# Group norm and gate per chunk of 128 tokens, and a mixed order of the attention units, in a hybrid decoder layer

## The edit

Group norm and gate of chunk c are done inside the weave, in the steps of chunk c + 1, with tokens on the partitions: the output is turned (four transposes), centred, squared, scaled by an inverse root that three Newton steps on VectorE give, turned back (four transposes) and gated. The samples are done in chunk 2 and at the start of chunk 3. For the last chunk the same work stands after the weave, between the splits and the first matmuls of the output projection, which begin with the four attention tiles. Each chunk now has two attention units of each query tile, in the order 3, 3, 2, 1, 2, 1, 0, 0. For that the mixed output is set to zero first and the compressed branch is added to it instead of being copied. The removed functions of VectorE stand in the kernel above.

```diff
+        sq_flat = sq[:, :, :].rearrange("p i n -> p (i n)")
+        y_rows, y_work = sq_flat[:, T:2 * T], XR[:, 12, 0:T]
+        y_mean, y_var, y_root, y_step = (st[:, 32 + 8 * i:40 + 8 * i] for i in range(4))
+        Y_OF = [(slice(0, P), slice(c * P, (c + 1) * P), P) for c in range(QT)] + [(slice(0, NB), slice(T, NT), NB)]
+        SAMPLES = QT
...
+        UNITS = [(qt, r, v) for r in range(R) for qt, v in ((3, 0), (3, 1), (2, 0), (1, 0), (2, 1), (1, 1), (0, 0), (0, 1))]
...
-            units = [(qt, r, v) for qt in range(QT) for r in range(R) for v in range(2)]
+            units = UNITS
...
+            def y_turned(c):
+                eng.wait_ge(*at(f"ys{c}"))
+                ps = open_(f"yt{c}", 3)
                 for f in range(4):
-                    turn_(ps[:, f * NB:(f + 1) * NB], ydt[:, f * P:(f + 1) * P], NB)\
-                        .then_inc(pe.done, pe.tick(*(["yd"] if f == 3 else ())))
+                    turn_(ps[:, f * P:(f + 1) * P], oT[:, 4 + f, c * P:(c + 1) * P], P)\
+                        .then_inc(pe.done, pe.tick(f"yt{c}"))
+            def y_back(c, at_bank):
+                rows, cols, n = Y_OF[c]
+                eng.wait_ge(*at(f"yn{c}"))
+                ps = open_(f"yb{c}", at_bank)
+                for f in range(4):
+                    turn_(ps[:, f * n:(f + 1) * n], y_rows[rows, f * P:(f + 1) * P], n)\
+                        .then_inc(pe.done, pe.tick(f"yb{c}"))
+            def y_gate(c, at_bank):
+                _, cols, n = Y_OF[c]
+                eng.wait_ge(*at("g2w"))
+                ps = open_(f"yg{c}", at_bank)
+                for f in range(4):
+                    mm(ps[:, f * n:(f + 1) * n], g2w[:, f * P:(f + 1) * P], XR[:, 13, 1 + cols.start:1 + cols.stop], start=True, stop=True)\
+                        .then_inc(pe.done, pe.tick(f"yg{c}"))
...
+                    if c and s == 0:
+                        if c == QT - 1:
+                            y_back(SAMPLES, 3)
+                            y_gate(SAMPLES, 2)
+                        y_turned(c - 1)
+                    if c and s == 4:
+                        y_gate(c - 1, 7)
+                        y_back(c - 1, 3)
...
-                    if i == 28:
-                        sample_output()
+            y_turned(QT - 1)
...
+            y_gate(QT - 1, 7)
...
-            eng.wait_ge(*at("yall"))
-            for f in range(5):
...
+            eng.wait_ge(*at(("lo", ("wo", 0))))
+            _, w1_, w2_ = split_parts(("wo", 0))
+            w1_, w2_ = (w.rearrange("p (k n) -> p k n", n=256) for w in (w1_, w2_))
+            pss = {(j, h): open_(f"wo{j}h{h}", 2 * j + h if j == 0 else 4 + h) for j in range(2) for h in range(2)}
+            def first_of_wo(j, h, ks):
+                lo, hi = HALFS[h]
+                for k in ks:
+                    eng.wait_ge(*at(f"olo{k}"))
+                    for i, (w, x) in enumerate(((w1_, o_hi), (w1_, o_lo), (w2_, o_hi))):
+                        last = k == KD - 1 and i == 2
+                        names = [f"wo{j}h{h}"] if last else []
+                        if last and j == 1 and h == 1:
+                            names.append(("used", ("wo", 0)))
+                        mm(pss[j, h][:, 0:hi - lo], w[:, k, j * P:(j + 1) * P], x[:, k, lo:hi], start=(k == 0 and i == 0), stop=last)\
+                            .then_inc(pe.done, pe.tick(*names))
+            first_of_wo(0, 0, range(4))
+            y_back(QT - 1, 6)
             pe.end("rwkv")
-            pe.stage("ffn")
-            for c in range(4):
+            first_of_wo(0, 1, range(4))
+            for h in range(2):
+                first_of_wo(1, h, range(4))
+            for j in range(2):
+                for h in range(2):
+                    first_of_wo(j, h, range(4, KD))
+            for c in range(1, 4):
                 eng.wait_ge(*at(("lo", ("wo", c))))
                 for j in range(2):
-                    dense(f"wo{2 * c + j}", ("wo", c), j, o_hi, o_lo, used=(j == 1), wait=None if c or j else "olo")
+                    dense(f"wo{2 * c + j}", ("wo", c), j, o_hi, o_lo, used=(j == 1))
...
+            def y_squares(c):
+                rows = Y_OF[c][0]
+                eng.wait_ge(*at(f"yc{c}"))
+                eng.activation(y_work[rows, :], y_rows[rows, :], ACT.Square)\
+                    .then_inc(ac.done, ac.tick(f"ysq{c}"))
...
+                    if s == 0 and c:
+                        y_squares(c - 1)
+                    if c == 2 and s == 5:
+                        y_squares(SAMPLES)
...
-            eng.wait_ge(*at(f"mixed{QT - 1}"))
+            eng.wait_ge(*at("mixed"))
             eng.wait_ge(*at("wkt"))
+            hi_of_input("o", lambda k: "wkt", tiles=[0, 1])
+            y_squares(QT - 1)
             hi_of_chunk(("wo", 0))
-            hi_of_input("o", lambda k: "wkt", tiles=range(4))
-            for f in range(4):
...
+            hi_of_input("o", lambda k: "wkt", tiles=[2, 3])
+            hi_of_chunk(("wo", 1))
             ac.end("rwkv")
             ac.stage("ffn")
-            hi_of_input("o", lambda k: f"yf{k - 4}", tiles=[6, 7])
+            hi_of_input("o", lambda k: f"yf{k - 4}", tiles=range(4, KD))
...
-                cp(oT[:, 0:R, qt * P:(qt + 1) * P], bank(f"ob{qt}").rearrange("p (r n) -> p r n", r=R))\
+                mixed = oT[:, 0:R, qt * P:(qt + 1) * P]
+                tt(mixed, mixed, bank(f"ob{qt}").rearrange("p (r n) -> p r n", r=R), ALU.add)\
...
+            def y_centred(c):
+                rows = Y_OF[c][0]
+                eng.wait_ge(*at("ydt" if c == SAMPLES else f"yt{c}"))
+                y = ydt if c == SAMPLES else bank(f"yt{c}")
+                heads = y.rearrange("p (h d) -> p h d", d=HD)
+                eng.tensor_reduce(y_mean[rows, :], heads, AX.X, ALU.add)\
+                    .then_inc(v_.done, v_.tick())
+                eng.wait_ge(*v_.latest())
+                ts(y_mean[rows, :], y_mean[rows, :], 1.0 / HD, None, ALU.mult)\
+                    .then_inc(v_.done, v_.tick())
+                eng.wait_ge(*v_.latest())
+                tt(y_rows[rows, :].rearrange("p (h d) -> p h d", d=HD), heads, y_mean[rows, :].unsqueeze(2).to_broadcast([rows.stop, NH, HD]), ALU.subtract)\
+                    .then_inc(v_.done, v_.tick(f"yc{c}", "yd" if c == SAMPLES else ("free", f"yt{c}")))
+            def y_variance(c):
+                rows = Y_OF[c][0]
+                eng.wait_ge(*at(f"ysq{c}"))
+                eng.tensor_reduce(y_var[rows, :], y_work[rows, :].rearrange("p (h d) -> p h d", d=HD), AX.X, ALU.add)\
+                    .then_inc(v_.done, v_.tick())
+                eng.wait_ge(*v_.latest())
+                ts(y_var[rows, :], y_var[rows, :], 1.0 / HD, GN_EPS, ALU.mult, ALU.add)\
+                    .then_inc(v_.done, v_.tick())
+                eng.wait_ge(*v_.latest())
+                ts(y_root[rows, :].bitcast(I32), y_var[rows, :].bitcast(I32), -0.5, 1597463007.0, ALU.mult, ALU.add)\
+                    .then_inc(v_.done, v_.tick())
+            def y_scaled(c):
+                rows = Y_OF[c][0]
+                eng.wait_ge(*v_.latest())
+                for _ in range(3):
+                    tt(y_step[rows, :], y_root[rows, :], y_root[rows, :], ALU.mult)\
+                        .then_inc(v_.done, v_.tick())
+                    eng.wait_ge(*v_.latest())
+                    stt(out=y_step[rows, :], in0=y_step[rows, :], scalar=-0.5, in1=y_var[rows, :], op0=ALU.mult, op1=ALU.mult)\
+                        .then_inc(v_.done, v_.tick())
+                    eng.wait_ge(*v_.latest())
+                    stt(out=y_root[rows, :], in0=y_step[rows, :], scalar=1.5, in1=y_root[rows, :], op0=ALU.add, op1=ALU.mult)\
+                        .then_inc(v_.done, v_.tick())
+                    eng.wait_ge(*v_.latest())
+                y = y_rows[rows, :].rearrange("p (h d) -> p h d", d=HD)
+                tt(y, y, y_root[rows, :].unsqueeze(2).to_broadcast([rows.stop, NH, HD]), ALU.mult)\
+                    .then_inc(v_.done, v_.tick(f"yn{c}"))
+            def y_gated(c):
+                _, cols, n = Y_OF[c]
+                work = y_work[:, 0:4 * n].rearrange("p (f n) -> p f n", f=4)
+                eng.wait_ge(*at(f"yb{c}"))
+                for f in range(4):
+                    stt(out=work[:, f, :], in0=bank(f"yb{c}")[:, f * n:(f + 1) * n], scalar=col("ln_w", f), in1=XR[:, 8 + f, 1 + cols.start:1 + cols.stop], op0=ALU.mult, op1=ALU.add)\
+                        .then_inc(v_.done, v_.tick(*([("free", f"yb{c}")] if f == 3 else [])))
+                eng.wait_ge(*v_.latest())
+                eng.wait_ge(*at(f"yg{c}"))
+                tt(oT[:, 4:8, cols], bank(f"yg{c}")[:, 0:4 * n].rearrange("p (f n) -> p f n", f=4), work, ALU.mult)\
+                    .then_inc(v_.done, v_.tick(("free", f"yg{c}"), *([f"yf{f}" for f in range(4)] if c == QT - 1 else [])))
...
-                cp(XR[:, 8 + f, 1:1 + NT], XR[:, 4 + f, 1:1 + NT])\
-                    .then_inc(v_.done, v_.tick())
```

(112 more changed lines are left out.)

## The program it belongs to

```python
def rwkv_mixer(xr, shift0, wkv0, lp):
    ...
    gate = jax.nn.sigmoid(gd) @ lp['g2']
    ...
    S, y = lax.scan(step, wkv0.astype(jnp.float32),
                    (tmaj(r_h), tmaj(heads(decay)), tmaj(k_h), tmaj(v_h), tmaj(-kk), tmaj(kk * a_h)))
    y = jnp.moveaxis(y, 0, 1)
    mu = jnp.mean(y, axis=-1, keepdims=True)
    var = jnp.mean(jnp.square(y - mu), axis=-1, keepdims=True)
    y = ((y - mu) * lax.rsqrt(var + GN_EPS)).reshape(B, T, RW) * lp['ln_w'] + lp['ln_b']
    bonus = jnp.sum(r_h * k_h * lp['r_k'], axis=-1, keepdims=True) * v_h
    y = (y + bonus.reshape(B, T, RW).astype(jnp.float32)) * gate
    return y.astype(xr.dtype), S, xr[:, -1]
...
    x = x + jnp.concatenate([o_nsa, o_rwkv], axis=-1) @ lp['w_out']
    hf = rmsnorm(x, lp['norm_ffn'])
    x = x + (jax.nn.silu(hf @ lp['w_gate']) * (hf @ lp['w_up'])) @ lp['w_down']
```

## Baseline

| | |
|---|---|
| time, median of 3 runs | 1136.51 us (1134.35 to 1138.66) |
| profiled execution | 1136.54 us, span 1134.8 us |
| PE busy | 1012.3 us, 89% |
| DVE busy | 583.9 us, 51% |
| ACT busy | 390.2 us, 34% |
| POOL busy | 226.9 us, 20% |
| chain that ended last | PE 71%, DVE 15%, POOL 6%, issue 4%, ACT 3% |

### One profiled run, no edit

The page is one execution under the profiler, slowest core; times in us unless marked ns, Lnnn a source line. Parts: engine busy times, 40 slices in busy tenths (PEclk is TensorE's granted clock), DMA queues, the critical chain, the costliest instruction groups (busy, mean ns, idle before and its releaser), DMA issues.

```text
span 1134.8 us, 21454 instructions
## 1 busy us (share of the span) xinstructions
PE 1012.3 (89%) x9152; PEld 920.6 (81%) x9152; DVE 583.9 (51%) x919; ACT 390.2 (34%) x754; POOL 226.9 (20%) x290
## 2 busy tenths in 40 slices
PE   5958899988778979998874999999999999999986
PEld 5957898965566756676663999999999999999886
DVE  5238767446256667565569446444444432231273
ACT  5324435233422334454551233232322221220531
POOL 8587650372014031000000320000000000010200
PEclk9968989989665779999997999999999999999989
DMA  7512344651030011100130323232322322332211
GB/s 213 135 42 77 114 146 109 207 155 62 6 84 2 1 39 40 39 2 2 35 85 0 94 77 110 75 112 75 105 83 90 97 73 95 103 102 75 75 38 76
DMA packets 85874, 89.39 MB, mean 79 GB/s; under 512 B 12302, under 2 KB 81108, under 8 KB 84884
## 3 DMA queue, kind: packets, MB, share of 16 engines
q1 hardware_dynamic: 78740, 65.21, 19.4%
q0 software_dynamic: 5872, 16.49, 4.7%
q10 hardware_dynamic: 1168, 6.32, 1.4%
HBM read 78.72 MB, written 11.37 MB: 79 GB/s over the span
## 4 chain that ended last, share of the span: by engine, by line
PE 71%; DVE 15%; POOL 6%; issue 4%; ACT 3%; POOLq 1%; ACTq 0%; DVEq 0%
PE psum L887 44%; PE psum L784 5%; PE psum L919 4%; PE psum L1126 2%; PE psum L1012 2%; PE psum L1477 1%; PE psum L1197 1%; DVE arena L2404 1%; PE psum L1170 1%; POOL arena L584 1%; PE psum L1261 1%; POOL XR L587 1%; DVE arena L2510 1%; PE psum L1136 1%; ACT arena L1819 1%
## 5 line engine op out<-in xcount | busy, mean ns | idle before, releaser
L887 PE MATMUL psum<-x_hi,w_hi 128*128 128x260 f32 x832 | 236.3, 284 | 5.9 <-DVE w_lo L2034 5.9
L887 PE MATMUL psum<-x_hi,w_lo 128*128 128x260 f32 x832 | 236.3, 284 | 0.0
L887 PE MATMUL psum<-x_lo,w_hi 128*128 128x260 f32 x832 | 235.9, 284 | 0.0
L887 PEld LDWEIGHTS psum<-x_hi,w_hi 128*128 128x128 f32 x832 | 157.5, 189 | 6.4 <-DVE w_lo L2034 6.3
L887 PEld LDWEIGHTS psum<-x_hi,w_lo 128*128 128x128 f32 x832 | 157.5, 189 | 0.0
L887 PEld LDWEIGHTS psum<-x_lo,w_hi 128*128 128x128 f32 x832 | 157.2, 189 | 0.1
L2034 DVE TENSOR_TENSOR w_lo<-ring,w_hi 128x2048 fp32r<-128x2048 f32 (+1 forms) x42 | 94.1, 2241 | 112.8 <-ACT w_hi L1521 112.8
L1521 ACT ACTIVATE w_hi<-ring 128x2048 fp32r<-128x2048 f32 (+1 forms) x42 | 78.4, 1866 | 111.3 <-PE psum L887 108.7
L784 PE MATMUL psum<-ident,arena 128*128 128x128 f32 (+3 forms) x492 | 90.0, 322 | 23.8 <-ACT arena L1819 6.5
L887 PE MATMUL psum<-act_hi,w_lo 128*128 128x260 f32 x352 | 99.5, 283 | 0.0
L887 PE MATMUL psum<-act_lo,w_hi 128*128 128x260 f32 x352 | 99.4, 282 | 0.0
(11 more groups left out here) (419 smaller groups left out, 2101.2 us busy)
## 6 DMA issues: line engine op xcount, KB each, us to landing
ring<-in_w_gate SPq DMA_DIRECT2D x11, 1024.0 KB, 5.2
ring<-in_w_up SPq DMA_DIRECT2D x11, 1024.0 KB, 5.4
ring<-in_w_down SPq DMA_DIRECT2D x8, 1024.0 KB, 4.9
ring<-in_w_in SPq DMA_DIRECT2D x12, 512.0 KB, 5.3
rwkv_factors<-arena ACTq DMA_DIRECT2D x4, 1024.0 KB, 6.7
ring<-in_cmp_w SPq DMA_DIRECT2D x4, 1024.0 KB, 5.6
ring<-in_w_ple_gate SPq DMA_DIRECT2D x4, 1024.0 KB, 4.9
ring<-in_w_in SPq DMA_DIRECT2D x3, 1056.0 KB, 5.3
```

The costliest lines, as they stand in the source:

```text
L887: mm(pss[h][:, 0:hi - lo], w[:, k, j * P:(j + 1) * P], x[:, k0 + k, lo:hi], start=(start and k == 0 and i == 0), stop=(stop and last))\
```

## A guess before measuring

Bound by the PE-VectorE round trip in the weave and by VectorE after it. Sum: 1136.5 - 24 (stretch after) + 8 (woven norm) - 2 (order) = 1118.5 us; predicted 1118 us, range 1107 to 1129 us.

## On the chip

Run time went down by 0.7%.

The changed kernel takes 1129.2 us (median of four runs, 1128.5 to 1130.8), against 1136.6 us before: the ratio is 0.993, with a 95% interval of 0.991 to 0.9949. It is 7.4 us faster; 18.5 us were forecast, and the time lies 0.2 us above the range. Measured beside the experiments, the kernel before took 1136.4 and 1136.8 us (medians of 19 and 17 executions).

A forecast was written before the change was run, and what follows sets the result against it.

The forecast's parts named there:

- The stretch after the weave would give 24 us: After the weave, VectorE-bound: second half of the first 96 matmuls starts about 18 us after it, not 36; 24 us saved.
- The 6 us counted for the half done by then: After the weave: PE can do half of the first 96 matmuls under VectorE's remaining work, about 6 us.
- The new order of units would be worth about -2 us: In the weave: chunk 3 loses perhaps 8 us, chunk 0 gains about as much less its idle time; -2 us.
- The woven norm would mostly fit VectorE's slack, 8 us on the path: In three chunks: about 2 us of PE and 7 us of VectorE each, mostly in slack; with samples 8 us added.
- The way to the other side that the forecast named: In the weave: small VectorE operations on round trips and larger units in chunks 0 and 1 cost 25 us together; 1138 us.

## Looking back

### Why the prediction was wrong

The main cause: the group norm and gate that were put into the weave do not fit its slack. They cost 16.6 us there, not the 8 us forecast. With them left out for chunks 0 to 2 and the samples the kernel took 1112.6 us (1108.5 to 1117.8), against 1129.2 us with them (1128.5 to 1130.8), and 1118 us had been forecast for the whole change. The traces of the two kernels differ by 16.4 us in the three chunks that hold the norm, and by 4.3 us in the first chunk, whose code is the same, so a part of the 16.6 us may be the clock's.

- *The stretch after the weave would give 24 us.* Right in mechanism and size, though one reading behind it was off. From the last copy of the weave to the end the profile shows 549.8 us before and 525.7 us after, 24.1 us less. VectorE no longer runs the norm of all 520 columns with four reciprocals of 3.39 us; PE begins the output projection 7.3 us after the weave, on the attention tiles, while VectorE does the norm of the last 128 tokens. The forecast took the matmul at 621.31 us of the kernel before for the start of the second half of the first 96. It was the nineteenth, and 78 were left. After the change the forty-ninth began 17.6 us after the weave, where 18 us had been forecast. The 6 us counted for the half done by then were 3.6 us for 30 matmuls at 0.12 us each and some 2 us for a start at half clock that the kernel before had and the changed kernel had got over: in that part the sum came out by luck.

- *The new order of units would be worth about -2 us.* Near, but not by the path forecast. The kernel before with only the order changed took 1137.9 us against 1136.4 us, and the interval goes from 0.7 us faster to 7.5 us slower. Chunk 3 and its rest gave back 7.5 us, where 8 us had been forecast. Chunk 0 was only 0.3 us longer (at a clock of 0.79 instead of 0.66), chunk 1 3.4 us. The forecast put nothing ahead of the weave, and there the stretch with the zeroing of the mixed output and a first unit of four key tiles took 4.7 us more. It was also wrong to take the order and the norm as independent. With the norm woven in, going back to the old order made the kernel 10.1 us slower (1139.3 us), as slow as before the change. In the traces the norm adds 13.1 us to chunk 3 and its rest with the old order and 9.5 us with the mixed one, which would fit large units meeting the inserted work. It also adds 7.7 against 3.5 us in chunk 1, where the units of the old order are small, so the reason is not shown.

- *The woven norm would mostly fit VectorE's slack, 8 us on the path.* This is the step that failed. The slack was real (VectorE waited 21.7 us in chunk 3 before the causal mask), but it was counted over a chunk, and the work was put elsewhere than where VectorE waits. The Newton steps stand in VectorE's queue ahead of the mask that releases the next inverse step. Each group (a chunk, or the samples) has nine small operations that wait for one another and take about 166 ns each on 128x8 elements, 0.2 us apart, and behind them the 0.69 us of the scaling; in the third step of chunk 3 PE sat idle for 2.68 us until that mask was there, and that step took 8.4 us in place of 5.0 us without the norm. Without the 36 Newton operations of the weave the kernel took 1119.9 us, 9.3 us less, where their own time is 7.2 us (36 x 0.2 us); two of its six executions stayed at 1132 us, though, at a lower mean clock (0.928 and 0.931, the others 0.940 and more), so that the 9.3 us hold some of the clock's luck.

  The Trainium skill, "VectorE: DVE Perf Modes", section "The TRN2 errata — SBUF-src ops pay a fixed extra latency per instruction", states (N + 151)/0.96 ns for an fp32 tensor_tensor add of N elements a partition, measured at N = 512 and 2048. For N = 8 that is 166 ns as an estimate from that page; the trace agrees, with a median of 166 ns for the first of the three operations of a Newton step, a tensor_tensor multiplication.

- *The samples were not priced by themselves.* Their norm works on 8 rows but has the same number of dependent operations as that of 128, and it all falls on the first step of chunk 3 or shortly ahead of it. That step took 12.8 us from one mask of scores to the next, and 8.2 us with the woven norm left out. Leaving out the samples' norm alone gave 1121.9 us, 7.3 us less than the change, with chunk 3 5.7 us shorter. The first chunk, which has no norm in it, was 4.6 us shorter in that trace as well, and three of the eight executions took 1126.8 to 1132.9 us, so 5.7 us is the part that stands where the samples' work is.

- *Of the clock the forecast said only that chunk 0 ran at 0.67.* In chunk 3 it is part of the price. In the first step PE waited 1.68 us for ScalarE, and behind that wait the granted clock fell from 1.00 to 0.50, that is from 2.4 to 1.2 GHz, for 10.0 us. The norm did not bring that fall: with the woven norm left out PE waited 1.78 us at the same place and the clock was 0.50 behind it for 6.8 us, and scores of 64x512 took 2.08 us in place of 1.13 us in both kernels. What the norm added to this step was a second wait of 1.56 us, for the mask behind the samples' Newton steps, and 3.25 us of matmuls for the samples and the turn of chunk 2, all at half clock. The granted clock of chunk 3 was 1.00 before, 0.93 with the mixed order alone, 0.93 with the woven norm left out and 0.89 after, so most of the fall came with the order.

  The Trainium skill, "TensorE: Matmul & The Clock Gate", section "What's actually happening", says that the array's clock is halved by default and activity releases it. The falls behind the waits of 1.68 and 1.78 us agree.

- *What stays open.* With variance and Newton steps moved ahead of the next unit's max the kernel did the same arithmetic in 1130.8 us, no faster. Chunk 3 was 4.2 us shorter: its three steps behind the first took 16.7 us in place of 20.2 us, and 17.2 us without the Newton steps, so in these traces it was their place that cost there. But chunks 1 and 2 were 3.0 and 4.2 us longer at clocks of 0.84 and 0.90 in place of 0.93 and 0.97, and chunk 0, with the same code, was 4.8 us shorter. Why the clock fell in those two chunks and not in the changed kernel isn't settled by these runs, and so neither is how much of the 9.3 us is the operations' place and how much is clock.

The way to the other side that the forecast named, small dependent operations that land on the round trips of the weave until it is 25 us longer, is close to what happened, at less than that size: the weave ended 18.5 us later, 15.6 us of it within the weave. The larger units in chunks 0 and 1, its other half, did not outweigh what chunk 3 gave back.

### What to carry to other kernels

Slack of an engine is read per step and at the place in its queue: look at what the next instruction behind an insertion releases, and not at the engine's idle sum over a stage. A chain of tiny dependent operations costs its number times the fixed time of one, whatever the rows (here 0.2 us for 8 rows as for 128). So a small remainder like the samples might better ride along with a large group or stay where nothing waits, which was not tried here. When work moves under other work, price it together with the load it will meet: the same move of the norm was worth 7.4 us with the mixed order of units and nothing with the old one (1139.3 us against 1136.4 us).

### What the runs showed that was not expected

- The same kernel ran through the same chunk at different granted clocks. Chunk 0, whose code is the same in the change and in the kernel with the Newton steps moved, took 62.2 us at 0.78 in one and 57.5 us at 0.85 in the other. Whole executions of one kernel spread by 11 us with the clock (1123.5 us at 0.938, 1134.6 us at 0.927), more than the change brings; differences of a few us between single traces in the weave prove nothing.
- A stretch of weave at half clock turns PE from one engine of a round trip into the bound: 11.00 us busy of 11.00 at 0.57, where the changed kernel has 9.17 us of 11.00 at 1.00 at about the same place (445 to 456 us).
- Beside GpSimd at work, a VectorE add whose two operands both lie in SBUF took far longer: of 128x256 elements (L2510) it took 2.34 us in chunk 1 of the kernel before, beside a GpSimd multiplication of 2.34 us, and 0.42 us in chunk 3, where GpSimd does nothing.
